# A decoder layer: v from unnormalised rows, splits moved on VectorE, fewer filler products

### What does this kernel compute?

```python
u = rms_norm(h, norm_mix)                 # h * rsqrt(mean(h*h) + eps) * gain
proj = u @ w_in                           # 1024 -> 512 (z) + 512 (v) + 2048 (gates)
y_pool = pool_mixer(z_pool, pool_w, pool_scale)
y_s = s5_ssm(v_ssm, a_re, a_im, log_dt, b_re, b_im, c_re, c_im, d_skip)   # diagonal complex scan over 512 steps
merged = gates[:, :D] * (y_pool @ br_pool) + gates[:, D:] * (glu(gelu(y_s)) @ br_ssm)
h = h + merged @ w_out
h = h + memory_cross_attention(rms_norm(h, norm_x), rms_norm(mem, norm_mem), ...)
h = h + hierarchical_moe(rms_norm(h, norm_ffn), ...)    # 16 experts, top 1 group, top 2 in it
return rms_norm(h, norm_final)
```

### Which lines change?

x is no longer scaled by its row norms before the transposes: TensorE transposes the raw rows as they land. The norms are put into a diagonal matrix, a product with all ones spreads them over the partitions (job "scale"), and VectorE multiplies the transposed x by them in place, once the first v projection has been made from the unscaled blocks; that projection is scaled as it is drained. The first half of the v weights has a load of its own, after the third tile of x has landed; the small loads of the SSM follow the z weights. On VectorE, the splits of v's operands and of z go ahead of the decay constants, g0 ahead of the second set of powers, g2 ahead of two scan steps, and the norm of the memory and g3 ahead of the carries. The fill ahead of the ranks has 12 products in place of 20. As the list has one job more, banks rotate by one, and the experts' banks 2 and 3 change places.

```diff
         jobs("xT", 8, "dve")
-        job("v", 0, 1, "act")
+        jobs("scale", 1, "act")
+        job("v", 0, 1, "dve")
+        job("v", 1, 4, "act")
+        jobs("cT", 1, "act")
+        jobs("vl", 8, "act")
         jobs("lam", 1, "dve")
-        job("v", 1, 2, "act")
-        jobs("cT", 1, "act")
-        job("v", 2, 4, "act")
-        jobs("vl", 8, "act")
...
+            sp.wait_ge(x_loaded[2], 16)
+            sp.dma_start(chunk("v", 8)[:, :, 0:HALF // 2], FRONT[0][1][:, :, 0:HALF // 2]).then_inc(v_loaded, 16)
             for c, (name, src, _) in enumerate(FRONT):
-                if name == "z":
+                if name == "g0":
                     sp.dma_start(cload[:, :, 0:64], ssm_c_re[0].rearrange("(t g) c n -> (g c) t n", t=4)).then_inc(ssmb_loaded, 16)
...
+                if name == "v":
+                    dst, src = dst[:, :, HALF // 2:], src[:, :, HALF // 2:]
                 sp.dma_start(dst, src).then_inc(slot_loaded[c % RAW], 16)
...
-            pool.dma_start(gain_mix, column(norm_mix), allow_slow_non_contiguous=True).then_inc(gain_loaded, 16)
+            pool.wait_ge(x_loaded[NT - 1], 16)
             for dst, src in ((gain_x, norm_x), (gain_mem, norm_mem), (pscale, pool_scale),
...
-                act.activation(ureg[:, 0:D], h[:, t, :], ACT.Square, scale=1 / 32, accum_out=ss_x[:, t:t + 1]).then_inc(x_squared, 1)
...
-            for t in range(NT):
-                act.wait_ge(x_rstd, t // 2 + 1)
-                act.activation(h[:, t, :], h[:, t, :], ACT.Copy, scale=rs_x[:, t:t + 1]).then_inc(x_normed, 1)
+                act.activation(squares, h[:, t, :], ACT.Square, scale=1 / 32, accum_out=ss_x[:, t:t + 1]).then_inc(x_squared, 1)
...
+            act.wait_ge(psum_filled, filled("scale", 0))
+            act.activation(scale_x, bank_of("scale", 0)[:, :], ACT.Copy).then_inc(act_drained, 1)
             act.wait_ge(*loaded("v"))
             act.activation(vw_hi, vw, ACT.Copy).then_inc(vw_rounded, 1)
+            for k in range(KD):
+                act.wait_ge(u_scaled, k + 1)
+                act.activation(u_hi[:, k, :], uT[:, k, :], ACT.Copy).then_inc(u_rounded, 1)
...
+            dve.wait_ge(x_squared, NT)
+            rstd(rs_x, ss_x, x_rstd)
+            dve.wait_ge(x_rstd, 1)
+            dve.wait_ge(consts_ready, 1)
+            tt(diag_x, ident[:, :].unsqueeze(1).to_broadcast([P, NT, P]), rs_x.unsqueeze(2).to_broadcast([P, NT, P]), ALU.mult).then_inc(x_diag, 1)
...
+            dve.wait_ge(psum_filled, filled("v", 0))
+            dve.wait_ge(*drained("scale", 0))
+            for k in range(KD):
+                tt(uT[:, k, :], uT[:, k, :], scale_x, ALU.mult).then_inc(u_scaled, 1)
+            dve.wait_ge(zero_stored, 64)
+            tt(vT[:, 0, :], bank_of("v", 0)[:, :], scale_x, ALU.mult).then_inc(dve_drained, 1)
+            dve.wait_ge(vw_rounded, 1)
+            tt(vw_lo, vw, vw_hi, ALU.subtract).then_inc(vw_split, 1)
+
+            dve.wait_ge(psum_filled, filled("v", 1))
+            for k in range(KD):
+                dve.wait_ge(u_rounded, k + 1)
+                tt(u_lo[:, k, :], uT[:, k, :], u_hi[:, k, :], ALU.subtract).then_inc(u_split, 1)
...
+            weights_lo("z")
             link(ts(g[15], g[11], 1.0, ALU.subtract))
...
             dve.wait_ge(psum_filled, filled("v", 3))
+            weights_lo("g0")
             link(scaled(cpow[:, :, 0:4, :], Cy, Cw, 0, 4))
-            weights_lo("g0")
...
             for j in range(1, SUP):
+                if j == SUP - 2:
+                    weights_lo("g2")
...
-            weights_lo("g2")
+            dve.wait_ge(mem_squared, MT)
+            rstd(rs_m, ss_m, mem_rstd)
+            weights_lo("g3")
...
             for t in range(NT):
-                pe.wait_ge(x_normed, t + 1)
+                pe.wait_ge(x_loaded[t], 16)
                 rows_to_columns("xT", h, t)
...
+            b_s, b = claim("scale", 0), claim("v", 0)
+            for k in range(KD):
+                if k == 0:
+                    pe.wait_ge(v_loaded, 16)
+                if k % 4 == 0:
+                    pe.wait_ge(*drained("xT", 6 + k // 4))
+                if k == 4:
+                    pe.wait_ge(x_diag, 1)
+                    mm(b_s[:, :], ones[:, :], diag_x.rearrange("p t c -> p (t c)"), True, True).then_inc(psum_filled, 1)
+                ins = mm(b[:, :], chunk("v", 8)[:, k, 0:P], uT[:, k, :], k == 0, k == KD - 1)
             ins.then_inc(psum_filled, 1)
...
+            b = claim("v", 1)
+            for k in range(KD):
+                pe.wait_ge(u_scaled, k + 1)
+                ins = mm(b[:, :], chunk("v", 8)[:, k, P:2 * P], uT[:, k, :], k == 0, k == KD - 1)
             ins.then_inc(psum_filled, 1)
...
             b = claim("rank", 0)
-            fill(b, 20)
+            fill(b, 12)
...
-                if e == 1:
-                    pe.wait_ge(*drained("index", 0))
...
             def up(e, c, b_):
+                if (e, c) == (0, 1):
+                    pe.wait_ge(*drained("index", 0))
...
-                up(e, 0, bank[2])
-                up(e, 1, bank[3])
+                up(e, 0, bank[3])
+                up(e, 1, bank[2])
```

More of the change, by code:

```diff
@@ L120, in bass_hybrid_decoder_layer @@
         gtmp = greg[:, 4096:6144]
+        squares = greg[:, 6144:7168]
+        scale_x = greg[:, 4096:4608]
+        diag_x = greg[:, 4608:5120].rearrange("p (t c) -> p t c", t=NT)
         gtmp_k = gtmp.rearrange("p (g k c) -> p g k c", g=SSM_G, k=4)
@@ L233, in bass_hybrid_decoder_layer @@
         dve_step, act_step, pool_step = sem("dve_step"), sem("act_step"), sem("pool_step")
-        x_squared, mem_squared, x_normed, mem_normed = sem("x_squared"), sem("mem_squared"), sem("x_normed"), sem("mem_normed")
+        x_squared, mem_squared, x_diag, mem_normed = sem("x_squared"), sem("mem_squared"), sem("x_diag"), sem("mem_normed")
+        v_loaded, u_scaled = sem("v_loaded"), sem("u_scaled")
         decay_ready, lam_ready, sines_ready = sem("decay_ready"), sem("lam_ready"), sem("sines_ready")
@@ L457, in _ @@
                     sp.dma_start(gc(B_s)[64:128], ssm_b_im[0].rearrange("g n c -> n g c")).then_inc(ssmb_loaded, 16)
-                if name == "g0":
                     sp.wait_ge(cols_loaded, 96)
@@ L684, in _ @@
             g = lamg
+            act.dma_start(gain_mix, norm_mix.rearrange("a (k p) -> p (a k)", p=P), allow_slow_non_contiguous=True).then_inc(gain_loaded, 16)
             act.dma_start(g[0], ssm_a_re[0]).then_inc(ssm_loaded, 16)
@@ L697, in _ @@
             for t in range(NT):
+                if t == 2:
+                    act.wait_ge(ssm_loaded, 48)
+                    link(act.activation(g[2][:, 1:2], g[2][:, 0:1], ACT.Exp))
+                    act.activation(g[3], g[0], ACT.Exp, scale=g[2][:, 1:2]).then_inc(decay_ready, 1)
                 act.wait_ge(x_loaded[t], 16)
@@ L700, in _ @@
                     act.wait_ge(x_squared, t)
-                act.activation(ureg[:, 0:D], h[:, t, :], ACT.Square, scale=1 / 32, accum_out=ss_x[:, t:t + 1]).then_inc(x_squared, 1)
-            act.wait_ge(ssm_loaded, 48)
-            link(act.activation(g[2][:, 1:2], g[2][:, 0:1], ACT.Exp))
-            act.activation(g[3], g[0], ACT.Exp, scale=g[2][:, 1:2]).then_inc(decay_ready, 1)
-            for t in range(NT):
-                act.wait_ge(x_rstd, t // 2 + 1)
-                act.activation(h[:, t, :], h[:, t, :], ACT.Copy, scale=rs_x[:, t:t + 1]).then_inc(x_normed, 1)
+                act.activation(squares, h[:, t, :], ACT.Square, scale=1 / 32, accum_out=ss_x[:, t:t + 1]).then_inc(x_squared, 1)
             act.wait_ge(angle_ready, 2)
@@ L741, in zp_drained @@
                 act.activation(zp[:, m, PADT:], bank_of("zp", m)[:, :], ACT.Copy).then_inc(act_drained, 1)
-            v_drained(0)
-            v_drained(1)
+            round_weights("z")
+            for m in range(1, 4):
+                v_drained(m)
             act.wait_ge(psum_filled, filled("cT", 0))
@@ L750, in _ @@
             act.activation(Cw[64:128], b[0:64, :], ACT.Copy, scale=-1.0).then_inc(act_drained, 1)
-            round_weights("z")
-            v_drained(2)
-            v_drained(3)
             for l in range(LCH):
@@ L1014, in _ @@
                 act.wait_ge(*product_done(0, e))
-                act.activation(silu, bank[2][0:CAP, :], ACT.Silu).then_inc(silu_ready, 1)
+                act.activation(silu, bank[3][0:CAP, :], ACT.Silu).then_inc(silu_ready, 1)
                 if e > 0:
@@ L1097, in rstd @@
                         link(ins)
-            for q in range(2):
-                dve.wait_ge(x_squared, 2 * q + 2)
-                rstd(rs_x[:, 2 * q:2 * q + 2], ss_x[:, 2 * q:2 * q + 2], x_rstd)
             dve.wait_ge(gain_loaded, 16)
@@ L1138, in _, with lo_of, weights_lo @@
             link(V.reciprocal(g[13], g[13]))
+            dve.wait_ge(psum_filled, filled("v", 0))
[10 more added lines that the diff above has]
+                tt(u_lo[:, k, :], uT[:, k, :], u_hi[:, k, :], ALU.subtract).then_inc(u_split, 1)
```

(40 more changed lines are left out.)

### What does the profiler show before the change?

One profiled execution on the slowest core, in us unless ns is written; L12 is line 12 of the kernel. 1 busy time (PEld: TensorE's weight loads), 2 busy tenths in 40 slices (PEclk: granted clock), 3 DMA queues, 4 the chain that ended last, 5 costly groups with the idle time before them and its releaser, 6 DMA issues.

```text
span 809.2 us, 9944 instructions
## 1 busy us (share of the span) xinstructions
PE 778.2 (96%) x3973; PEld 612.7 (76%) x3973; DVE 604.8 (75%) x827; ACT 430.4 (53%) x477; POOL 96.6 (12%) x152
## 2 busy tenths in 40 slices
PE   2999999999999999999999999999999999999994
PEld 2588987889988888888767888777777777777763
DVE  4899999973556484471447468999989899998967
ACT  5644733323286132353454133777887878778742
POOL 6000011010000000000010000117201011000560
PEclk9999999999999999999999989999999999999998
DMA  9604135944974426232030285999999999999982
GB/s 253 216 4 169 63 89 164 137 147 157 320 289 173 170 102 259 99 110 104 1 105 1 105 321 218 340 396 330 327 371 393 404 400 402 400 391 406 376 161 105
DMA packets 44703, 181.68 MB, mean 225 GB/s; under 512 B 8496, under 2 KB 12656, under 8 KB 38192
## 3 DMA queue, kind: packets, MB, share of 16 engines
q1 hardware_dynamic: 36496, 155.46, 53.7%
q0 software_dynamic: 6560, 20.44, 9.1%
q10 hardware_dynamic: 1600, 5.13, 1.6%
HBM read 167.00 MB, written 17.95 MB: 229 GB/s over the span
## 4 chain that ended last, share of the span: by engine, by line
PE 88%; DVE 4%; DMA 4%; ACT 2%; issue 1%; SPq 0%; DVEq 0%
PE bank L1731 84%; PE bank L1734 4%; DMA slot<-in_w_in_dram 2%; DMA slot<-in_glu_w_dram 2%; DVE slot_r L1076 1%; DVE areg L1076 1%; DVE areg_r L1076 1%; ACT slot_r L737 0%; ACT memreg L837 0%; DVE hreg L1076 0%; ACT greg_r L902 0%; ACT slot_r L833 0%; ACT hreg_r L840 0%; SPq L451 0%; DVE slot L1080 0%
## 5 line engine op out<-in xcount | busy, mean ns | idle before, releaser
L1731 PE MATMUL bank<-slot_r 128*128 128x512 f32 (+1 forms) x672 | 206.6, 372 | 0.2 <-DVE slot_r L1076 0.2
L1731 PE MATMUL bank<-slot_r,greg_r 128*96 128x512 f32 (+1 forms) x416 | 153.1, 393 | 0.0
L1731 PEld LDWEIGHTS bank<-slot_r 128*128 128x128 f32 x672 | 122.1, 189 | 22.3 <-issue 0.6
L1076 DVE TENSOR_TENSOR slot_r<-slot,kvreg_r 128x2048 fp32r<-128x2048 f32 x48 | 109.5, 2285 | 14.0 <-ACT kvreg_r L932 13.6
L1076 DVE TENSOR_TENSOR slot_r<-slot,ureg_r 128x2048 fp32r<-128x2048 f32 x48 | 109.3, 2285 | 8.9 <-ACT ureg_r L932 8.3
L932 ACT ACTIVATE kvreg_r<-slot 128x2048 fp32r<-128x2048 f32 x48 | 91.8, 1915 | 20.1 <-PE bank L1731 20.1
L932 ACT ACTIVATE ureg_r<-slot 128x2048 fp32r<-128x2048 f32 x48 | 91.9, 1915 | 16.9 <-PE bank L1731 15.7
L1731 PEld LDWEIGHTS bank<-slot_r,greg_r 128*96 128x96 f32 (+1 forms) x416 | 71.4, 172 | 23.6 <-issue 0.5
L1076 DVE TENSOR_TENSOR slot_r<-slot,slot_r 128x2048 fp32r<-128x2048 f32 x35 | 78.6, 2287 | 12.7 <-ACT slot_r L737 9.9
L1731 PE MATMUL bank<-ureg_r,greg_r 128*96 128x512 f32 x256 | 83.4, 396 | 0.0
L1731 PE MATMUL bank<-kvreg_r,greg_r 128*96 128x512 f32 x256 | 83.4, 397 | 0.0
(11 more groups left out here) (282 smaller groups left out, 1234.3 us busy)
## 6 DMA issues: line engine op xcount, KB each, us to landing
slot<-in_exp_w_dram SPq DMA_DIRECT2D x48, 2048.0 KB, 18.4
slot<-in_w_in_dram SPq DMA_DIRECT2D x6, 2048.0 KB, 9.3
slot<-in_x_wkv_dram SPq DMA_DIRECT2D x4, 2048.0 KB, 11.1
y_d<-greg ACTq DMA_DIRECT2D x13, 384.0 KB, 10.0
gate_d<-greg POOLq DMA_DIRECT2D x16, 256.0 KB, 3.9
greg<-gate_d SPq DMA_DIRECT2D x2, 2048.0 KB, 7.2
slot<-in_w_out_dram SPq DMA_DIRECT2D x2, 2048.0 KB, 10.0
slot<-in_x_wq_dram SPq DMA_DIRECT2D x2, 2048.0 KB, 10.2
```

What stands on the lines that cost most here:

```text
L1076: return V.tensor_tensor(out=o_, in0=a, in1=b, op=op)
L1731: return nc.tensor.matmul(o_, lhsT=l_, rhs=r_, start=first, stop=last)
```

### How fast was the old version?

| | |
|---|---|
| the profiled execution's own time, and its span | 811.24 us, 809.2 us |
| TensorE busy | 778.2 us (96%) |
| VectorE, ScalarE busy | 604.8 us (75%), 430.4 us (53%) |
| granted TensorE clock, mean | 0.991 |
| DMA from 0 to 8 us | 246 GB/s |
| first transposes of x; first v product | 13.57 us; 20.32 us |
| TensorE idle, 60 to 200 us | 0 |
| ScalarE drains the ninth gate projection (first with g2) | 146.84 us |
| VectorE drains the first transposed memory block | 170.44 us |
| granted clock, 482 to 486 us; 488 to 490 us | 0.50; 1.00 |
| VectorE begins the three subtractions and products that end in the mask of the ranks | 486.32 us |
| TensorE, wait for another engine or a DMA, 500 to 800 us | 1.8 us |

### Faster or slower?

Run time went down by 0.76%.

The changed kernel took 805.11 us (median of 4 runs, 803.92 to 807.34), the kernel before 811.32 us in the same series (809.76 to 811.88). The ratio is 0.9924, with a 95% interval of 0.9903 to 0.9944: about 6.2 us faster. The profiled executions have spans of 803.7 and 809.2 us, 5.5 us apart.

What follows compares the result with a forecast made beforehand. The prediction took TensorE to bound the kernel: 4.9 us from the earlier start plus 1.65 at the ranks gave 6.5 us at best, less 1.1 for late weights and tight VectorE work. It forecast 805.9 us, range 802.8 to 809.8.

Steps and rivals of the forecast that it cites:

- Before, the first v product waits for the v weights: Front of the old kernel: the two leading v products wait for w_in, landing 16.82 us after its issue at 2.65 us.
- That TensorE sets the pace, so an earlier start is kept to the end: TensorE, hardly idle from 20.32 to 490 us, binds the kernel; experts stay TensorE's and keep both gains.
- The first weights land at 14 us: Front: only 1 MB of weights precedes the first v product, estimated to land at 14 us; old stream 246 GB/s.
- Product and scale product end near 22, the split products start at 31, 4.9 us won: Front: eight products (7.11 us) and scale product (0.9) end near 22; split products start about 31, not 35.89.
- the way to a slower kernel: Front: sparse transposes and idling halve the clock; v's first product runs 7 us longer, 813 us total; chance of slower 0.06.
- VectorE is later by 7 us, and the g2 split is just in time: VectorE's scan work about 7 us later, including a 4.5 us wait; g2 split ends near 136.3, wanted about 136.5.
- The shorter fill is worth the 1.65 us that VectorE waited for the ranks: Ranks: 20 unused products take 7.55 us at clock 0.5; twelve end near 487.1, so VectorE's 1.65 us wait goes.
- The sum: Whole kernel: 4.9 + 1.65 = 6.5 us at best, 1.1 taken off for late weights and tight VectorE work.

### Why the prediction came out as it did

The kernel was forecast at 805.9 us (802.8 to 809.8) and took 805.11 us.

**The main cause** of the gain is that TensorE starts its first v product at 13.74 us instead of 20.32 us, and for this the change needs two things at once: x transposed without waiting for its norms, and only half of the v weights ahead of the product. With the raw transposes kept and v loaded in one piece of 2 MB, the load took 9.97 us instead of 5.12, the split products began 5.24 us later than in the changed kernel, and the kernel took 810.97 us against 811.38 before, no gain. With v in two loads but x still normalised first, the transposes ended at 20.04 us, the product started at 21.19 and the kernel took 811.51 us against 812.25, no gain that the runs resolve (ratio 0.9987, 0.9972 to 1.0002). Both together, with the old fill of 20 products, gave 805.65 us against 811.38. The change also issues the v load later, behind the third tile of x, and holds the small loads of the SSM and of the gain columns back. What these moves are worth by themselves is not shown, as no kernel here leaves them out.

**Before, the first v product waits for the v weights.** This reading was incomplete. The weights landed at 19.5 us, but VectorE finished copying the last transposed block of x only at 20.21 us, and the product began at 20.32. Loading faster alone could not have moved it, as the kernel with v in two loads shows. The change moved both at once, so the misreading cost the forecast nothing, but it is no merit of the working.

**That TensorE sets the pace, so an earlier start is kept to the end.** This was right. The start of the split products of v moved by 3.58 us, that of the router by 3.43, and the experts took 314.87 us in both kernels.

**The first weights land at 14 us.** Right: TensorE was released at 13.49. The Trainium skill (DMA: Bandwidth & Descriptors, Anatomy of one DMA — SWDGE (gpsimd) path) puts one transfer issued by GpSimd at about 2.0 us plus its bytes over 436 GB/s; taken over to these loads, which the sync engine issues, that is an estimate of 4.4 us for 1 MB and 6.8 for 2 MB. The trace does not agree: it has 5.12 and 9.97 us with other loads under way, and the gap between the two sizes, 4.85 us, is twice what the formula gives.

**Product and scale product end near 22, the split products start at 31, 4.9 us won.** The step was mis-sized: they started at 32.31, and the term measured 3.58 us. The sum left out one thing that is larger than the 1.3 us missing: the first four blocks ran at 0.50 of the clock and took 5.37 us instead of 3.60, 1.8 us more; the product had started some 0.3 us sooner than forecast. With five unused products put between and behind the transposes the clock was 1.00 and the same four blocks took 3.60 us. The clock also was 1.00 in one of three profiled executions without them, so that these products kept it up is not shown. The Trainium skill (TensorE: Matmul & The Clock Gate, HAM oscillation — how this bites in real kernels) describes products that run at the lower clock after a wait for a DMA; the trace agrees as far as it goes, with a wait of 1.9 us after thin transposes in the changed kernel and one of 6.2 us with v in one load. The lower clock had been named as the way to a slower kernel, at 7 us and 813 us in total. It came at a quarter of that size, because it lasted 3.4 us and not the whole product, and in one execution with the same start (it had the wait too, 1.8 us) it did not come at all.

**VectorE is later by 7 us, and the g2 split is just in time.** Right in its mechanism: 8.3 us later, the wait for the transposed decay constants 4.75 (forecast 4.5), the split ready at 137.7 (forecast 136.3) and wanted at 138.4 (forecast 136.5). That the margin is thin was shown by moving only this split back behind the last two scan steps: TensorE waited 8.1 us, restarted at half clock, and the kernel took 816.14 us against 812.25 before, worse than with no change at all. The moves on VectorE are what lets the earlier start through. By themselves they had nothing to win, since TensorE waited only 0.2 us in all for splits of weights between 30 and 480 us before; but that is argued, as no kernel here has them alone.

**The shorter fill is worth the 1.65 us that VectorE waited for the ranks.** This was right only for one length of the low clock. The forecast took the low clock near the fill for fixed, and all 20 products to run at it, while it was over at about 487.9 us and the last 1.7 us of the fill ran at 1.00. In the profiles it lasted 3.4, 6.8 or 10.2 us. At 6.8 us eight products fewer were worth 1.6 us (15.01 to 13.40 us, in the kernel before, for the stage from the router's 48 products to the products that pick out the first expert's tokens); at 3.4 us they were worth 0.5 (13.43 to 12.92, in the changed kernel), since VectorE's chain then ends last. The stage of the changed kernel gave 2.1 us, of which 1.6 appear with all 20 products left in, where the low clock was shorter, and 0.5 by the fill. That the change shortened it is not shown: in two further profiles that have the same code at this stage, one with unused products ahead of v and one with the g2 split moved back, it lasted 6.8 us and the stage took 13.86 and 13.33 us with 12 products. So the 2.1 us are of this execution, and partly luck. Timed by itself on the kernel before, the shorter fill gave 810.55 us against 811.38 (ratio 0.9987, 0.9974 to 1.0000).

**The sum.** 6.5 us at best less 1.1 for doubts, 5.4 in all, against 5.5 in the spans and 6.2 in the medians. The total is right partly because errors met: the front brought 1.3 us less than its term, the ranks 0.4 more, and the 1.1 was taken off for late weights and a late VectorE, neither of which came. The five unused products ahead of v are a warning from the other side: in the profiled execution they won 1.15 us up to the router, the clock then was low for 6.8 us at the ranks, and 0.9 of it was lost. The median was 805.50 us, and its uncertainty is too wide to say whether any of it stays. Why the low stretch there is once 3.4 and once 6.8 us long remains open; no kernel here isolates it.

### What carries over to other kernels?

When the first product of a TensorE-bound kernel waits for both data and weights, shorten both paths in one step: either alone gave nothing here, together about 6 us. Ask then which engine the work was moved onto and how late it becomes (here VectorE's scan ran 8.3 us later, while TensorE's split products began 3.6 us earlier), and reorder it by the time at which each result is wanted. A gain of one or two microseconds in front of a stage in which TensorE works thinly can be undone there by the clock, as one profile here shows, so time it, and read the granted clock in both executions before naming a cause.

### What did the runs show of the hardware?

The stretches at the lower clock had lengths near 3.4, 6.8 and 10.2 us, for nearly the same instructions around them: the router's 48 products with 20 columns each, after which the clock was low, took 5.43 us with the fall just behind them and 7.94 us with the fall after some 2.7 us of them. TensorE had no gap in these products. The clock can also fall while TensorE waits: with v in one load it fell at about 15.9 us, and the product that began at 18.74 us ran at 0.50 until about 22.7. A wait of 8.1 us in the middle of dense work cost 9.9 us, the last 1.8 by the clock. And the same kind of transfer from the same tensor took 5.12 us for 1 MB and 9.97 us for 2 MB, while the small loads of the SSM and the columns of gains were under way beside it: halving the bytes ahead of the first product was worth 4.85 us.
